# Raw rows transposed before their norms are known, norms applied behind the projections, and array halves alternated

**Trace summary.** How to read it: one execution, slowest core, us unless ns; L and a number is a source line. 1 busy time by engine, 2 the same in 40 slices (tenths; PEclk the granted TensorE clock), 3 DMA queues, 4 the chain that set the end, 5 groups by cost and what they waited for, 6 DMA issues and landing times.

```text
span 796.1 us, 16356 instructions
## 1 busy us (share of the span) xinstructions
PE 695.0 (87%) x7084; PEld 526.9 (66%) x7084; DVE 355.8 (45%) x734; ACT 218.3 (27%) x544; POOL 92.4 (12%) x122
## 2 busy tenths in 40 slices
PE   4999999899987989889999998988797279999932
PEld 3884788778877888878956446766356267777711
DVE  4210028996146667558542132455425832222217
ACT  4250113332332222244521011422312012222223
POOL 0100000000376400000000000000000034434210
PEclk9999999999999999996898998996897589999966
DMA  9732313000210100021225602022639579999735
GB/s 321 262 107 104 108 49 110 1 0 1 62 65 4 56 4 4 4 62 68 100 106 141 239 1 106 27 57 76 237 113 397 232 250 409 407 405 405 278 131 217
DMA packets 42493, 113.91 MB, mean 143 GB/s; under 512 B 10187, under 2 KB 12677, under 8 KB 41116
## 3 DMA queue, kind: packets, MB, share of 16 engines
q1 hardware_dynamic: 36964, 102.18, 34.9%
q0 software_dynamic: 4864, 8.53, 3.0%
q10 hardware_dynamic: 592, 2.13, 0.7%
HBM read 105.88 MB, written 16.24 MB: 153 GB/s over the span
## 4 chain that ended last, share of the span: by engine, by line
PE 77%; DVE 13%; ACT 3%; DMA 3%; issue 2%; SPq 0%; POOLq 0%; DVEq 0%
PE bank L905 58%; PE bank L1574 7%; PE bank L909 5%; PE bank L1588 4%; PE bank L1560 3%; DVE arena L2009 1%; PE bank L1582 1%; DMA arena<-pair_d 1%; DMA arena<-in_norm_mix 1%; ACT arena L1767 1%; DVE arena L2146 1%; DVE arena L2473 1%; DMA arena<-hn_d,arena 1%; ACT arena L1747 1%; DVE arena L2465 0%
## 5 line engine op out<-in xcount | busy, mean ns | idle before, releaser
L905 PE MATMUL bank<-arena 64*64 64x64 f32 (+12 forms) x5284 | 527.3, 294 | 53.7 <-DMA arena<-pair_d 11.6
L905 PEld LDWEIGHTS bank<-arena 64*64 64x64 f32 (+5 forms) x5284 | 393.8, 156 | 176.3 <-issue 105.9
L909 PE MATMUL bank<-arena 128*128 128x128 f32 (+5 forms) x392 | 53.2, 284 | 23.8 <-DMA arena<-in_norm_mix 10.1
L1574 PEld LDWEIGHTS bank<-arena 128*64 128x64 f32 x1024 | 57.5, 136 | 19.8 <-issue 19.8
L909 PEld LDWEIGHTS bank<-arena 128*128 128x128 f32 (+5 forms) x392 | 46.4, 158 | 36.4 <-DMA arena<-in_norm_mix 10.1
L1574 PE MATMUL bank<-arena 128*64 128x128 f32 x1024 | 62.5, 274 | 0.0
L861 POOL DMA_INDIRECT arena<-hn_d,arena x16 | 16.7, 1046 | 389.6 <-DVE arena L2412 369.0
L2433 DVE TENSOR_TENSOR arena<-bank,arena 128x512 f32<-128x512 f32 x32 | 22.2, 692 | 53.9 <-PE bank L1560 53.9
L1679 ACT COPY arena<-bank 128x260 f32<-128x260 f32 x40 | 15.0, 376 | 108.4 <-PE bank L905 108.4
L865 POOL DMA_INDIRECT pair_d<-arena x32 | 31.9, 996 | 60.1 <-ACT arena L1892 53.2
L1783 ACT COPY arena<-bank 128x256 f32<-128x256 f32 x56 | 20.9, 373 | 65.5 <-PE bank L905 63.9
(11 more groups left out here) (241 smaller groups left out, 538.0 us busy)
## 6 DMA issues: line engine op xcount, KB each, us to landing
arena<-in_w_exp_gate SPq DMA_DIRECT2D x32, 512.0 KB, 11.0
arena<-in_w_exp_up SPq DMA_DIRECT2D x32, 512.0 KB, 13.1
arena<-in_w_exp_down SPq DMA_DIRECT2D x32, 512.0 KB, 14.2
arena<-in_w_in SPq DMA_DIRECT2D x5, 2048.0 KB, 9.2
arena<-in_x_prompt SPq DMA_DIRECT2D x8, 512.0 KB, 5.8
arena<-in_w_out SPq DMA_DIRECT2D x2, 2048.0 KB, 8.5
arena<-in_cache_mem_k SPq DMA_DIRECT2D x8, 512.0 KB, 7.5
arena<-in_cache_mem_v SPq DMA_DIRECT2D x8, 512.0 KB, 3.7
```

Of the source, the lines that this page charges most:

```text
L905: last[0] = pe.matmul(out, lhsT, rhs, start=start, stop=stop, skip_group_check=True)
L909: last[0] = pe.transpose(out, in_, ident[0:n, 0:n])
L1574: ins = pe.matmul(o[BS * g:BS * g + BS, 0:2 * BS].rearrange("p (a f) -> p a f", a=2), rows[:, k, :], w[:, 0:2, lo:lo + BS], start=k == 0, ...
```

**Starting point.**

| | us |
|---|---|
| median of 3 runs | 796.18 |
| lowest, highest | 795.25, 797.35 |
| span of the profiled execution | 796.1 |
| its granted TensorE clock, mean | 0.920 |
| PE busy | 695.0 (87%) |
| DVE busy | 355.8 (45%) |
| ACT busy | 218.3 (27%) |
| POOL busy | 92.4 (12%) |
| chain that ended last, by engine | PE 77%, DVE 13%, ACT 3%, DMA 3%, issue 2% |

**Task.**

```python
def rms_norm(x, gain):
    xf = x.astype(F32)
    y = xf * lax.rsqrt(jnp.mean(xf * xf, axis=-1, keepdims=True) + NORM_EPS)
    return (y * gain.astype(F32)).astype(x.dtype)

def hybrid_mixer(h, ...):                 # h = rms_norm(x, norm_mix)
    proj = h @ w_in                       # 1024 x 2560: 14 chunks of 128 for RWKV, 6 for the window attention
    ...
# inside the RWKV time mix: prev is the token before, sample rows take it from shift_prev
xm = pf + (prev - pf) * mu_shift
w = -softplus(-(w_decay0 + tanh(xw) @ w_decay_up)) - 0.5      # low rank, 64 -> 512
a = sigmoid(a0 + xa @ w_a_up)                                 # low rank, 64 -> 512
# window attention of the samples: scores of one query token over 128 cached keys, then the weighted values
s = einsum('btkgd,bskd->bkgts', q, k) * Dh ** -0.5
o = einsum('bkgts,bskd->btkgd', softmax_with_sink(s), v)
```

**Modification.** The rows are transposed as they land, without their norm; the gain is still applied at the eviction. The inverse norms are computed by ScalarE and VectorE meanwhile, and spread over all partitions by matmuls of a broadcast column with the identity (`norms_spread`, copied into `rstd_rows`). Chunks 12 to 15 are projected from the unnormalised operand and scaled in place by VectorE afterwards (`scaled_in_place`); after chunk 15, Pool scales the operand `hA` itself, eight products, and the other chunks read the scaled one. The gain gets its own semaphore and an earlier place in the queue, and the first weights arrive in two halves. The parameter transposes move behind chunk 12, and the memory rows are scaled behind chunk 13. Finally the low-rank products, the samples' scores and the samples' outputs are issued so that consecutive matmuls use different halves of the array.

```diff
--- before.py
+++ after.py
@@ -54,7 +54,8 @@
 
 
 
-FRONT_ORDER = [("proj", 12), ("proj", 13), ("proj", 14), ("lora_in", 0), ("proj", 15), ("mT", 0), ("lora", 0), ("mem", 0),
+RAW_CHUNKS = (12, 13, 14, 15)
+FRONT_ORDER = [("proj", 12), ("rstd", 0), ("par", 0), ("proj", 13), ("rows", 0), ("proj", 14), ("lora_in", 0), ("proj", 15), ("mT", 0), ("lora", 0), ("mem", 0),
                ("proj", 4), ("proj", 5), ("proj", 6), ("proj", 7), ("proj", 0), ("pre", 0), ("proj", 1), ("pre", 1),
                ("sums", 0), ("post", 0), ("proj", 2), ("sums", 1), ("pre", 2), ("post", 1), ("proj", 3), ("proj", 8),
                ("sums", 2), ("pre", 3), ("post", 2), ("proj", 9), ("proj", 10), ("sums", 3), ("post", 3),
@@ -128,16 +129,19 @@
     g = []
     for t in range(TILES + 1):
         g += [(("xT", t, i), "v") for i in range(2)]
-    g += [(("par",), "v"), (("shift_in",), "v")]
     for what, n in FRONT_ORDER:
         if what == "proj":
             g += [(("proj", n, s), "a") for s in range(2)]
+        elif what == "rstd":
+            g += [(("rstd", i), "v") for i in range(2)]
+        elif what == "par":
+            g += [(("par",), "v"), (("shift_in",), "v")]
         elif what == "last":
             g += [(("proj", j, n), "a") for j in (18, 19)]
         elif what == "mT":
             g += [(("mT", t, i), "v") for t in range(2) for i in range(2)]
         elif what == "lora":
-            g += [((key, c, s), "a") for key in ("lora_w", "lora_a") for c in range(4) for s in range(2)]
+            g += [((key, c, s), "a") for c in range(4) for s in range(2) for key in ("lora_w", "lora_a")]
         elif what == "mem":
             g += [((key, t), "a") for key in ("mk", "mv", "mkT") for t in range(2)]
         elif what == "sums":
@@ -287,6 +291,7 @@
         reset = arena[:, at["x"] + 4160:at["x"] + 4160 + SEQ]
         tmp = [arena[:, at["x"] + 4672 + i * NT:at["x"] + 4672 + (i + 1) * NT] for i in range(9)]
         assert at["x"] + 4672 + 9 * NT <= at["_end"] and at["tokV"] == at["x"] + 5 * D
+        rstd_rows = tmp[8]
         sq, csum, tail, diffs = tmp[0:2], tmp[2:4], tmp[4:6], tmp[6:8]
         Bt = hA[:, 0:4, :]
         Kt = hA[:, 4:8, :]
@@ -450,7 +455,7 @@
         s_diag = sem("first_tile_weights_on_diagonals")
         s_pC = sem("first_tile_combined")
         s_yhalf = sem("outputs_of_the_tile_itself_summed")
-        s_first = sem("identity_and_first_gain_loaded")
+        s_first = sem("identity_loaded")
         s_par = sem("params_loaded")
         s_x = [sem(f"x_loaded{t}") for t in range(5)]
         s_mem = sem("mem_loaded")
@@ -458,6 +463,10 @@
         s_sq = sem("row_norms_ready")
         s_eps = sem("eps_set")
         s_xn = sem("rows_normed")
+        s_ms = sem("token_norms_inverted")
+        s_gain = sem("first_gain_loaded")
+        s_wfirst = sem("first_half_of_first_weights_loaded")
+        s_scaled = sem("normed_operand_scaled")
         s_vz = sem("vector_zeroed")
         v_ch = sem("vector_chain")
         a_ch = sem("scalar_chain")
@@ -609,11 +618,13 @@
 
             sp.dma_start(x[:, 0, :], A["x_prompt"][0, 0:P, :]).then_inc(s_x[0], 16)
             sp.dma_start(ident, c[:, 0:P]).then_inc(s_first, 16)
+            load_gain(0, "norm_mix", s_gain)
             for t in range(1, TILES):
                 sp.dma_start(x[:, t, :], A["x_prompt"][0, t * P:(t + 1) * P, :]).then_inc(s_x[t], 16)
-            load_gain(0, "norm_mix", s_first)
             sp.dma_start(x[0:NS, 4, :], A["x_sample"][:, 0, :]).then_inc(s_x[4], 16)
-            load_first(0)
+            _, s, src, k = loads[0]
+            sp.dma_start(weights(("w_in", 3))[:, :, 0:2 * P], src[:, :, 0:2 * P]).then_inc(s_wfirst, 16)
+            sp.dma_start(weights(("w_in", 3))[:, :, 2 * P:], src[:, :, 2 * P:]).then_inc(s_w[s], 16)
             sp.dma_start(srow[0:NS, :], A["state_rwkv_shift"][0]).then_inc(s_par, 16)
             r = 0
             for name, n in PAR_ROWS:
@@ -800,7 +811,7 @@
         def _(pool):
 
             pool.wait_ge(s_const, 64)
-            pool.wait_ge(s_first, 32)
+            pool.wait_ge(s_first, 16)
             pool.tensor_copy(maskAB[CH:P, :, 0:CH], maskAB[CH:P, :, CH:P]).then_inc(s_mask, 1)
             pool.wait_ge(s_mask, 1)
             pool.tensor_copy(maskAB[:, 0:4:2, CH:P], maskAB[:, 1:4:2, 0:CH]).then_inc(s_mask, 1)
@@ -808,6 +819,10 @@
             pool.wait_ge(s_mask, 3)
             pool.tensor_scalar(below, maskAB[:, 1, 0:CH], -1.0, 1.0, ALU.mult, ALU.add).then_inc(s_mask, 1)
             pool.tensor_tensor(chunk_ident, ident[:, 0:CH], ident[:, CH:P], ALU.add).then_inc(s_mask, 1)
+            pool.wait_ge(full, place[("proj", 15, 1)] + 1)
+            done(pool, ("rstd", 1))
+            for k in range(KD):
+                pool.tensor_tensor(hA[:, k, :], hA[:, k, :], rstd_rows, ALU.mult).then_inc(s_scaled, 1)
             pool.wait_ge(s_inv, 1)
             pool.wait_ge(s_prep, 4)
             for n in range(NCH):
@@ -912,10 +927,10 @@
                 last[0].then_inc(full, 1)
 
 
-            pe.wait_ge(s_first, 32)
+            pe.wait_ge(s_first, 16)
             for t in range(TILES + 1):
                 R = tile_rows(t)
-                pe.wait_ge(s_xn, t + 1)
+                pe.wait_ge(s_x[t], 16)
                 for i in range(2):
                     o = reuse(pe, ("xT", t, i))
                     xk = x[0:R, t, :].rearrange("p (q k) -> p k q", k=KD)
@@ -923,19 +938,36 @@
                         tr(o[:, k * P:k * P + R], xk[:, 4 * i + k, :])
                     close()
 
-            pe.wait_ge(s_par, 16 * 12)
-            o = reuse(pe, ("par",))
-            tr(o[:, 0:42], prow[0:42, :])
-            close()
-            o = reuse(pe, ("shift_in",))
-            for j in range(RW):
-                tr(o[:, NS * j:NS * j + NS], srow[0:NS, j * P:(j + 1) * P])
-            close()
+            def params_turned():
+                pe.wait_ge(s_par, 16 * 12)
+                o = reuse(pe, ("par",))
+                tr(o[:, 0:42], prow[0:42, :])
+                close()
+                o = reuse(pe, ("shift_in",))
+                for j in range(RW):
+                    tr(o[:, NS * j:NS * j + NS], srow[0:NS, j * P:(j + 1) * P])
+                close()
+
+            def norms_spread():
+
+                pe.wait_ge(s_ms, TILES + 1)
+                o = reuse(pe, ("rstd", 0))
+                for t in range(TILES):
+                    mm(o[:, t * P:(t + 1) * P], small[:, t:t + 1].to_broadcast([P, P]), ident)
+                close()
+                o = reuse(pe, ("rstd", 1))
+                mm(o[:, 0:NS], small[0:NS, TILES:TILES + 1].to_broadcast([NS, P]), ident[0:NS, 0:NS])
+                close()
 
             def project(j, halves=(0, 1)):
                 grp = j // 4
                 key = ("w_in", grp)
-                weights_in(pe, key)
+                if j in RAW_CHUNKS[:2]:
+                    pe.wait_ge(s_wfirst, 16)
+                else:
+                    weights_in(pe, key)
+                if j not in RAW_CHUNKS:
+                    pe.wait_ge(s_scaled, KD)
                 w = weights(key)
                 for s in halves:
                     o = reuse(pe, ("proj", j, s))
@@ -946,7 +978,7 @@
 
             def memory_rows_T():
                 for t in range(2):
-                    pe.wait_ge(s_xn, 6 + t)
+                    pe.wait_ge(s_xn, 1 + t)
                     for i in range(2):
                         o = reuse(pe, ("mT", t, i))
                         xk = memX[:, t, :].rearrange("p (q k) -> p k q", k=KD)
@@ -957,9 +989,9 @@
             def lora_products():
                 pe.wait_ge(s_const, 64)
                 pe.wait_ge(s_act, 1)
-                for key, b in (("lora_w", 0), ("lora_a", 64)):
-                    for c in range(4):
-                        for s in range(2):
+                for c in range(4):
+                    for s in range(2):
+                        for key, b in (("lora_w", 0), ("lora_a", 64)):
                             o = reuse(pe, (key, c, s))
                             mm(o[:, 0:HALF], lora[b:b + 64, c * P:(c + 1) * P],
                                PR[b:b + 64, 12, 1 + s * HALF:1 + (s + 1) * HALF])
@@ -1032,6 +1064,10 @@
             for what, n in FRONT_ORDER:
                 if what == "proj":
                     project(n)
+                elif what == "rstd":
+                    norms_spread()
+                elif what == "par":
+                    params_turned()
                 elif what == "last":
                     project(18, (n,))
                     project(19, (n,))
@@ -1316,12 +1352,13 @@
             def sample_scores(*_):
                 done(pe, ("kT", 1))
                 done(pe, ("qd", 1))
-                for g in range(2):
-                    o = reuse(pe, ("ss", g))
-                    for b in range(NS):
-                        mm(o[:, 4 * b:4 * b + 4], kTs[64 * g:64 * g + 64, b, :],
+                o = [reuse(pe, ("ss", g)) for g in range(2)]
```

(79 more changed lines are left out.)

**Estimate beforehand.** TensorE was taken as the chain nearly without a gap from the projections' start at 19.95 us. Terms -6.7 + 0.9 - 2.5 - 1.0 = -9.3 us gave 787.0 us, range 782.5 to 793.0.

**Outcome.** New time over old: 0.9852, so faster.

| | before | after |
|---|---|---|
| median, us | 796.36 (4 runs) | 786.56 (4 runs) |
| lowest to highest, us | 795.25 to 797.35 | 785.1 to 789.72 |
| ratio, 95% interval | | 0.9852 (0.9818 to 0.9886) |
| span of the profiled execution, us | 796.1 | 784.2 |
| its granted TensorE clock, mean | 0.920 | 0.924 |

By the medians the kernel became 9.8 us faster. The ratio is not the quotient of these two medians; taken by itself it stands for 11.8 us, between 9.1 and 14.5.

The account below looks back on a forecast made before the run.

Parts of the forecast that it names:

- The earlier start of the projections: Front: transposes wait for raw rows alone, gain lands near 6.5 us, projections start near 13.2 us instead of 19.95: -6.7 us.
- The cost of the norms: Behind chunk 12: spreading the norms is a new piece of about 0.9 us; the parameter transposes only move.
- The clock: Open term outside the sum: an earlier, sparser start may keep TensorE's granted clock low longer, some 2 to 4 us.
- The low-rank products: Sixteen products, 6.5 us before: with both array halves TensorE runs eight banks ahead and leaves about 2.5 us earlier.
- The samples' products: Samples' scores and outputs, small matmuls: estimated at -1 us.
- The strongest way to slower: Mixes hold up tanh, weights land after 20 us, low clock lasts through chunks 12 and 13: about 801 us; slower 0.03.

**Why the prediction was right, and which terms were off.**

The prediction was 787.0 us, and 786.56 us was measured, against 796.36 us before. The cause of the gain is that two parts of about equal size both act on a chain that is TensorE nearly all the way: transposing raw rows, with the norms applied behind the projections, gained 4.9 us when run alone (ratio 0.9938, 0.9902 to 0.9974), and alternating the array halves in the low-rank products and the samples' scores and outputs gained 5.4 us when run alone (0.9932, 0.9900 to 0.9964). That the sum came within half a microsecond is partly luck: its terms missed by up to 1.7 us each, in both directions.

**The earlier start of the projections was sized nearly right, but another wait set it.** I had said that the transposes would wait for raw rows alone, that VectorE's evictions with the gain would set the pace from the gain's landing near 6.5 us on, and that the projections would start near 13.2 us. They started at 13.70 us instead of 19.95 us: -6.25 us where -6.7 us was forecast. But the gain landed at 5.0 us and held nothing. The evictions took 5.9 us of VectorE's time from 6.13 us on, with 0.8 us of waits for transposes whose rows landed at 7.0, 9.0 and 10.4 us, and ended at 12.81 us. What came last was the first half of the first weights, landed at 13.6 us. In two more traces with this front evictions and weights were done within 0.2 us of each other, and the projections started at 13.98 and 14.06 us. So two conditions now end within 0.8 us of each other there, and shortening one alone would bring no more than that.

Splitting the first weights was part of this. Whole, they landed at 15.9 us in the kernel before and at 17.2 us with the gain loaded early, which cost nothing while the projections started at 19.95 us or later. Had they stayed whole, the projections would have waited for them, and by these two landings 2 to 3.5 us of the 6.25 us would be lost; this is an estimate, and the split was not tested apart.

**VectorE's chain, not the gain's transfer, had held the front.** The profile before puts 6.97 us of its chain down to the gain's transfer, and this invites the reading that an early gain would suffice. In the kernel before with the gain loaded third and under its own semaphore, the transposes started at 9.66 us instead of 10.06, released by the scaled rows. These had been ready at 9.57 us in the kernel before, ahead of the transfer's end at 10.02 us: the transfer was the last to arrive and hid another wait of nearly its length. Behind it each row tile took VectorE about 2 us, for scaling and two evictions. That kernel took 1.002 times as long as before (0.9984 to 1.0055), but its time also holds a new wait for parameter rows that landed only at 19.6 us.

**The cost of the norms was too low, since I left the moved transposes out.** I had charged 0.9 us for spreading the norms and said that the parameter transposes only move. Spreading took about 1.4 us (the piece of 42 matmuls, 8.46 us, less 7.1 us for chunk 12 at 3.54 us per half, which is 21.24 us over the six halves of chunks 13 to 15). The parameter transposes, 1.15 us, are no new work, but the start at 13.70 us counts their absence and the time until the next stage counts them again. Together 2.55 us.

**The clock had the other sign.** I had named it as a risk outside the sum: an earlier and sparser start might keep it low for 2 to 4 us longer. In the three traces of kernels that still normalise the rows first it is granted at 0.50, the lower of its two levels, for 3.4 us (kernel before) to 6.8 us, beginning at 19.3 to 20.1 us and so around the start of the projections; in the kernel before:

```profile
20.00:22.00 2.00, 2.00 (x5) 1.51 (x6) 0.26 (x1) 0.00 (x0) 0.00 (x0) 0.53 1.06 271
22.00:24.00 2.00, 2.00 (x7) 1.62 (x6) 0.00 (x0) 0.00 (x0) 0.00 (x0) 0.62 1.10 274
24.00:26.00 2.00, 2.00 (x11) 1.73 (x10) 0.00 (x0) 1.42 (x4) 0.00 (x0) 1.00 1.04 345
```

There 5 and 7 matmuls fit into 2 us, and 11 at full clock. The eight halves of chunks 12 to 15 took 29.94 us where eight times 3.54 us is 28.3: 1.6 us lost, and 2.5 and 2.6 us in the two other traces. In the changed kernel these chunks run at full pace from their start, and the loss is gone. The sum at the memory rows' transposes is -6.25 + 1.15 + 1.4 - 1.6 = -5.3 us, by the traces -5.35 us, where I had forecast -5.8 us: the missed transposes and the missed clock nearly cancelled.

This isn't sure in every execution. With the new front and the old orders of the array halves, a kernel that differs only in later work, the first 42 matmuls took 10.05 us against 8.46 us in the full change. In 14 to 18 us it executed 11 matmuls and the full change 20, and its matmuls started 0.433 us apart up to 17.2 us, where the trace's first entry on the clock stands, and 0.219 us apart from there. In the changed kernel that entry stands at 8.9 us, in a third trace with this front at 11.7 us, both before the projections, and the third took 8.46 us too. So about 1.6 us of the front's gain depends on when the clock rises in one execution. What makes it rise later or fall again was not tested apart.

**The low-rank products gained less than forecast.** I had said that with both halves at work TensorE could run eight banks ahead of ScalarE and leave 2.5 us earlier. The stretch to the first memory product fell from 6.5 us to 5.0 us, -1.5 us. With the halves alternated on the kernel before it fell to 4.5 us, and so it did when VectorE's in-place scaling of chunk 15 was put behind its evictions of the memory rows' transposes. So 0.5 us is lost because that product (1.23 us) holds up evictions whose banks the low-rank products need: in the changed kernel TensorE waits for them until 48.87 us, and its low-rank weight loads then last until 50.92 us. Without that delay ScalarE is the limit. Its sixteen evictions took 6.0 us in each of the three kernels with alternated halves, and the first memory product takes the bank that the ninth one frees: with the halves alone, at about 54.27 + 9 x 0.375 = 57.65 us, and that product's weights are loaded from 58.01 us on. The Trainium skill, "TensorEngine Tiling (Array Packing)", section "PSUM Bottleneck", says that tiling speeds up TensorE but not the evacuation of PSUM; the traces agree, with 6.51 us of evictions before and 6.03 us after. The same page, section "Key Properties", says that different tiles can load weights and multiply in parallel; here the 32 weight loads of the low-rank products fell from 6.13 us to 4.14 us of busy time with the halves alone alternated.

**The samples' products gained more than forecast.** I had put 1 us down for them without a row. The block with the scores fell from 10.32 us to 8.97 us, so 1.35 us. With the halves alternated on the kernel before it took 8.98 us, and with only the gain moved 10.30 us. With the new front and the old orders it took 11.63 us, at a granted clock of 0.62 over 383 to 395 us where the kernel before had 0.74: a low clock can move this block as much as the change did. The outputs took 1.96 us off TensorE, of which 1.34 us arrived, since the output projection then waits for VectorE's final products. Together 2.7 us.

**The sum.** -5.35 (to the memory transposes), -1.47 (low-rank), -1.35 (scores) and -1.34 (outputs) make -9.5 us. The medians differ by 9.8 us, and the recorded ratio of 0.9852 (0.9818 to 0.9886) stands for 11.8 us. The profiled executions differ by 11.9 us, and the largest rest is the first 32 matmuls of the output projection, 16.80 us before and 15.67 us after; the other 1.3 us are spread in small amounts over what follows. These 32 matmuls also took 15.67 us with the front alone and with the halves alone, and 16.30 us with the early gain. The slower ones had the lower granted clock (0.83 in the 18 us of this stage before, 0.90 in the 17 us of it after). Since neither the scatter of the clock nor an effect of either part can be told from one trace of each, this 1.1 us is left out of the sum. The front alone shows how far one trace can stray: its distance to the kernel before was 0.9 us at the output projection and 5.8 us at the first expert products, with the same work in between.

**The strongest way to slower did not come.** I had feared that the mixes, now behind the memory norms, would hold up tanh. ScalarE began tanh's table load at 37.96 us right behind chunk 14's eviction, as before only earlier, and the low-rank products did not wait for it. Pool's eight scalings of the operand ran from 44.63 to 53.6 us, and the first chunk that needs them starts at 79.9 us.

**What to carry to other kernels.**

- A wait put down to one transfer ends when the last of several conditions is met. Before shortening it, look up when the second-last was met; here VectorE's rows were ready half a microsecond ahead of the transfer, and moving the transfer alone started the transposes only 0.4 us earlier. When a chain has been shortened, look again at what now ends last: here it was the first weights, which before had landed 4 us ahead of their use.
- Work that commutes with a matmul (here a scale for each token) can move off the path in front of it to an idle engine behind it. Count what then moves onto the path as well, and look at what the added pieces delay on the engine that frees the banks.
- Alternating array halves pays at once where small matmuls are the chain, but only down to the pace of the engine that evicts their results: price that floor first.

**What the runs showed of the hardware.**

The issue of one transfer can hold up the queue for long. The transfer of 56 KB of shift state, right behind the first weights, was issued in 0.87 us in the kernel before. With the halves alone, where SyncE's program is the same, it took 2.44 us; with the gain third 3.39 us. Where the first weights come in two halves it took 4.69, 4.95 and 3.33 us, and in the last of these the second half before it took 3.10 us to issue instead of 1.36 or 1.27 us. Here is the changed kernel:

```profile
4.66 1.36 SPq L627 DMA_DIRECT2D arena<-in_w_in  x1
...
6.06 4.69 SPq L628 DMA_DIRECT2D arena<-in_state_rwkv_shift  x1
10.79 0.32 SPq L634 DMA_DIRECT2D arena<-in_mu_shift  x1
```

All later transfers are issued behind it, `mu_shift`, the first of the parameters, at 10.79 us instead of 5.65. In 15 to 16 us of the changed kernel the DMA engines moved 124 GB/s, against 347 GB/s in 13 to 14 us. It cost nothing there, as the parameter transposes had moved behind chunk 12 and ran at 22.16 us without a wait; with the gain early and the old order it became the wait to 19.64 us. What makes the issue wait was not tested.

A printed clock of 1.00 in the first microseconds can stand for no measurement. The entries on the granted clock in these six traces begin at 8.9 to 17.2 us, and ahead of the first one TensorE's matmuls of 128 and 260 columns ran at half pace in each of them, the lower of its two levels: in the kernel before, with a first entry at 13.3 us, eight transposes took 1.99 us at 10.06 us and 1.16 us at 15.73 us, and the views print 1.00 for both.
